# Projection stage of a hybrid diffusion block: weight halves moved off GpSimd, jobs and sums reordered

**Profile.** The page is one execution under the profiler, slowest core; times in us unless marked ns, Lnnn a source line. Parts: engine busy times, 40 slices in busy tenths (PEclk is TensorE's granted clock), DMA queues, the critical chain, the costliest instruction groups (busy, mean ns, idle before and its releaser), DMA issues. The chain is left out here.

```text
span 2219.2 us, 27216 instructions; the slowest of 8 cores (2195.6 to 2219.2 us)
## 1 busy us (share of the span) xinstructions
PE 1646.2 (74%) x10350; PEld 1451.5 (65%) x10350; DVE 1377.4 (62%) x2001; ACT 898.8 (41%) x1501; POOL 1000.0 (45%) x613
## 2 busy tenths in 40 slices
PE   6787777777859666665178898888888687787876
PEld 3447666666748555553067887887887586676775
DVE  1542445555427888888435655665656374998886
ACT  3311333333334444444335555554454246333333
POOL 0106444444338666662145655555555131454443
PEclk9888888888979888887579999999999697888887
DMA  7643212221132111100223003012000362444441
GB/s 243 211 137 105 74 64 74 79 79 60 41 118 83 51 54 50 48 29 8 72 76 101 12 11 96 15 41 68 13 15 1 93 209 78 152 152 161 152 162 67
DMA packets 68192, 186.03 MB, mean 84 GB/s; under 512 B 10544, under 2 KB 33200, under 8 KB 64864
## 3 DMA queue, kind: packets, MB, share of 16 engines
q1 hardware_dynamic: 57696, 158.05, 22.6%
q10 hardware_dynamic: 10368, 26.25, 3.3%
HBM read 162.69 MB, written 21.58 MB: 83 GB/s over the span
## 5 line engine op out<-in xcount | busy, mean ns | idle before, releaser
L1306 POOL TENSOR_TENSOR d_am<-d_at,d_level 128x512 fp32r<-128x512 f32 (+1 forms) x224 | 257.8, 1167 | 309.9 <-PE d_ps_x L1398 178.3
L1871 POOL TENSOR_TENSOR m_w_lo<-m_raw,m_w_hi 128x1024 fp32r<-128x1024 f32 x76 | 186.1, 2465 | 254.7 <-ACT m_w_hi L1866 254.5
L1552 DVE TENSOR_TENSOR d_tt<-d_tt,d_ps_x 128x512 fp32r<-128x512 f32 (+1 forms) x192 | 123.8, 651 | 174.1 <-PE d_ps_x L1407 172.7
L619 PE MATMUL p_ps_d<-u_hi,p_w_hi 128*128 128x396 f32 (+3 forms) x640 | 199.9, 312 | 11.4 <-POOL p_w_lo L518 11.4
L619 PE MATMUL p_ps_d<-u_hi,p_w_lo 128*128 128x396 f32 (+3 forms) x640 | 197.4, 308 | 0.0
L619 PE MATMUL p_ps_d<-u_lo,p_w_hi 128*128 128x396 f32 (+3 forms) x640 | 196.5, 307 | 0.0
L921 PE MATMUL l_ps_g<-l_xc,l_wg 128*128 128x512 f32 (+1 forms) x192 | 89.2, 624 | 124.9 <-ACT l_r L1056 124.9
L1714 ACT ACTIVATE d_ut<-d_ps_u 128x512 fp32r<-128x512 f32 (+1 forms) x192 | 107.4, 571 | 183.5 <-PE d_ps_u L1412 176.7
L1709 ACT ACTIVATE d_xs<-d_ps_x 128x512 fp32r<-128x512 f32 (+1 forms) x224 | 124.9, 573 | 118.2 <-PE d_ps_x L1398 97.5
L909 PE MATMUL l_ps_d<-u_hi,l_w_hi 128*128 128x256 f32 (+3 forms) x448 | 137.9, 308 | 21.3 <-POOL l_w_lo L518 15.2
L1407 PE MATMUL d_ps_x<-d_xs,d_ut 128*128 128x256 f32 x720 | 125.2, 299 | 38.0 <-ACT d_xs L1709 37.0
(11 more groups left out here) (330 smaller groups left out, 4925.5 us busy)
## 6 DMA issues: line engine op xcount, KB each, us to landing
m_raw<-in_w_up SPq DMA_DIRECT2D x64, 512.0 KB, 3.5
p_raw<-in_w_in SPq DMA_DIRECT2D x32, 512.0 KB, 3.6
l_raw<-in_w_in SPq DMA_DIRECT2D x32, 512.0 KB, 3.6
m_raw<-in_w_down SPq DMA_DIRECT2D x32, 512.0 KB, 3.5
a_ada_w<-in_w_ada SPq DMA_DIRECT2D x14, 1024.0 KB, 9.2
m_raw<-in_w_merge SPq DMA_DIRECT2D x24, 512.0 KB, 4.7
g_ada_w<-in_w_ada SPq DMA_DIRECT2D x10, 1024.0 KB, 10.4
d_rbt<-decay_scratch SPq DMA_DIRECT2D x60, 128.0 KB, 4.2
```

What stands on the lines that cost most here:

```text
L619: mm = e.matmul(ps_d[no % 3][:, 0:width], wt[:, slot, k, :], u[:, k, c0:c0 + width], start=(i == 0), stop=(i == 3 * KT - 1))
L1306: e.tensor_tensor(by_two(am[half][:, l % 2], n), by_two(at[half], n), spread(level_mask[:, s:s + n // 2, l, :]), ALU.mult).then_inc(am_ok[ ...
L1552: e.tensor_tensor(tt[half][:, 0:n], tt[half][:, 0:n].bitcast(F32), of4(ps_x[half])[:, 0:n], ALU.add).then_inc(tt_ok[half], 1)
L1871: e.tensor_tensor(w.lo[:, slot], w.raw[:, slot], w.hi[:, slot].bitcast(F32), ALU.subtract).then_inc(w.lo_ok[slot], 1)
```

**Old kernel.**

- median of 3 runs: 2220.73 us (2220.53 to 2248.31)
- span of the profiled execution, slowest core: 2219.2 us
- spans of the eight cores: 2195.6 to 2219.2 us
- TensorE busy over the span: 1646.2 us (74%)
- VectorE, ScalarE, GpSimd busy over the span: 1377.4, 898.8, 1000.0 us
- mean granted TensorE clock: 0.865 on the slowest core
- first product of `project`: 184.6 us
- first instruction of the next stage, `rg_lru`: 644.1 us

**Task.**

```python
u = modulate(rmsnorm(h, g_pre_mix[l]), m_c[0], m_c[1], m_x[0], m_x[1], n_ctx)
q, k, v, z, a, b, xl, yl, mg = jnp.split(u @ w_in[l], split_at, axis=-1)
...
qkv = jax.nn.silu(seg_dwconv1d(jnp.concatenate([q, k, v], axis=-1), w_conv, n_ctx, DN_CONV // 2))
q, k, v = jnp.split(qkv.astype(f32), 3, axis=-1)
heads = lambda t: t.reshape(B, T, DN_HEADS, DN_HEAD_DIM)
q = l2norm(heads(q)) * DN_HEAD_DIM ** -0.5
k = l2norm(heads(k))
v = heads(v)
...
o = rmsnorm(o, onorm) * jax.nn.silu(heads(z).astype(f32))
```

**Patch.**

- GpSimd has no work left in `project`. ScalarE makes the high half of each weight by a copy (`high_weight`), VectorE the low half (`low_weight`). Both make four tiles ahead of the job that uses them (`AHEAD = w.slots - 1`); the number of slots, five, stays.
- The order of the jobs in a head is keys, queries, z, values. The sums of squares are made after values instead of after z.
- VectorE's order per head: convolve values of the head before, normalise its keys and queries, a low half, copy its value rows, convolve keys, a low half, convolve queries, a low half, square queries, a low half.
- ScalarE's order: logarithms of the head before (queries and keys together), first key group, exponentials (queries and keys together), second key group, Silu of values of the head before, and so on; the square of keys is ScalarE's now (`ACT.Square`). Queries are stored with the keys, value rows separately.
- The semaphores of the taps, of the convolutions and of Silu are separate for keys and values. The matmuls of each job, the tiles, the loads and the other stages are the same.

```diff
+def high_weight(e, w, n, mm_ok, products):
+    slot, raw = n % w.slots, n % w.raw_slots
+    e.wait_ge(w.loaded[raw], 16 * (n // w.raw_slots) + 16)
+    wait(e, mm_ok, products)
+    e.activation(w.hi[:, slot], w.raw[:, raw], ACT.Copy).then_inc(w.hi_ok[slot], 1)
+
+def low_weight(e, w, n):
+    slot, raw = n % w.slots, n % w.raw_slots
+    e.wait_ge(w.hi_ok[slot], n // w.slots + 1)
+    e.tensor_tensor(w.lo[:, slot], w.raw[:, raw], w.hi[:, slot].bitcast(F32), ALU.subtract).then_inc(w.lo_ok[slot], 1)
...
+        AHEAD = w.slots - 1
...
-        KINDS = ("k", "v", "q", "z")
+        KINDS = ("k", "q", "z", "v")
...
-        @block.gpsimd
-        def _(e):
-            def square_keys(h):
...
-                e.tensor_tensor(nt[:], cv[:, 0], cv[:, 0], ALU.mult).then_inc(sq_ok, 1)
-            for n, (kind, h) in enumerate(JOBS):
-                split_weight(e, sh, w, n, mm_ok, products_of(n - w.slots))
-                if kind == "k" and h:
-                    square_keys(h - 1)
-            square_keys(HEADS - 1)
...
                 if kind == "k" and h:
                     after_keys(h - 1)
-                if kind == "z":
+                if kind == "v":
                     query_sums(h)
                     key_sums(h)
...
             for h in range(HEADS):
-                convolve(0, h)
+                n = 4 * h + AHEAD
+                if h:
+                    convolve(1, h - 1)
+                    normalise_keys(h - 1)
+                    normalise_queries(h - 1)
+                low(n)
                 if h:
                     copy_rows(h - 1)
-                convolve(1, h)
+                convolve(0, h)
+                low(n + 1)
                 convolve_queries(h)
-                normalise_keys(h)
-                normalise_queries(h)
+                low(n + 2)
+                square_queries(h)
+                low(n + 3)
...
+            def square_keys(h):
+                e.wait_ge(ksilu, h + 1)
+                wait(e, nrm, h)
+                e.activation(nt[:], cv[:, 0], ACT.Square).then_inc(sq_ok, 1)
...
             for h in range(HEADS):
-                evacuate("k", h)
+                n = 4 * h + AHEAD
+                if h:
+                    norm_logs(h - 1)
+                evacuate("k", h, 0)
+                if h:
+                    norm_powers(h - 1)
+                evacuate("k", h, 1)
+                if h:
+                    silu_values(h - 1)
+                high(n)
+                evacuate("k", h, 2)
+                if h:
+                    store_keys(h - 1)
+                evacuate("k", h, 3)
                 if h:
                     key_rows(h - 1)
+                evacuate("q", h, 0)
+                high(n + 1)
+                evacuate("z", h, 0)
+                if h:
+                    store_values(h - 1)
+                silu_queries(h)
+                evacuate("v", h, 0)
                 silu_keys(h)
-                evacuate("v", h)
-                if h:
-                    store_head(h - 1)
-                evacuate("q", h)
-                evacuate("z", h)
-                silu_values(h)
-                silu_queries(h)
-                query_norms(h)
-                key_norms(h)
-                store_keys(h)
+                square_keys(h)
+                high(n + 2)
+                evacuate("v", h, 1)
+                evacuate("v", h, 2)
+                high(n + 3)
+                evacuate("v", h, 3)
```

More of the change, by code:

```diff
@@ L559, in project @@
         ps_x = [ctx.enter_context(nc.psum_tensor(f"p_ps_x{i}", [P, 512], F32)) for i in range(SIDE_BANKS)]
-        mm_ok, evac, tap, conv_ok, silu_ok = (sem(f"p_{x}") for x in ("mm_ok", "evac", "tap", "conv_ok", "silu_ok"))
+        mm_ok, evac, ksilu, vsilu = (sem(f"p_{x}") for x in ("mm_ok", "evac", "ksilu", "vsilu"))
+        tap = [sem(f"p_tap_{x}") for x in "kv"]
+        conv_ok = [sem(f"p_conv_{x}") for x in "kv"]
         sq_ok, side_ps, side_ok, exp_ok, nrm = (sem(f"p_{x}") for x in ("sq_ok", "side_ps", "side_ok", "exp_ok", "nrm"))
@@ L571, in project @@
         PER_HEAD = 10
-        FIRST_GROUP = {"k": 0, "v": 4, "q": 8, "z": 9}
+        FIRST_GROUP = {"k": 0, "q": 4, "z": 5, "v": 6}
         group_no = lambda kind, h, g=0: h * PER_HEAD + FIRST_GROUP[kind] + g
@@ L648, in after_keys @@
                 to_rows("kr", h, kc)
-                e.wait_ge(silu_ok, 2 * h + 2)
+                e.wait_ge(vsilu, h + 1)
                 to_rows("vr", h, vc)
@@ L667, in convolve @@
                 j = 1 + which
-                last_group = group_no("kv"[which], h, 3)
-                e.wait_ge(evac, last_group + 1)
-                wait(e, (nrm, silu_ok)[which], (h, 2 * h)[which])
+                e.wait_ge(evac, group_no("kv"[which], h, 3) + 1)
+                if which == 0:
+                    wait(e, nrm, h)
+                else:
+                    wait(e, vsilu, h)
                 for t in range(W_CONV):
-                    no = (2 * h + which) * 3 + t
                     if t == 0:
-                        e.tensor_scalar(cv[:, which], pad[:, which, 0:CVN], taps(0, j, h), None, ALU.mult).then_inc(tap, 1)
+                        e.tensor_scalar(cv[:, which], pad[:, which, 0:CVN], taps(0, j, h), None, ALU.mult).then_inc(tap[which], 1)
                     else:
-                        e.wait_ge(tap, no)
+                        e.wait_ge(tap[which], 3 * h + t)
                         e.scalar_tensor_tensor(out=cv[:, which], in0=pad[:, which, t:t + CVN], scalar=taps(t, j, h), in1=cv[:, which],
-                                               op0=ALU.mult, op1=ALU.add).then_inc(conv_ok if t == W_CONV - 1 else tap, 1)
+                                               op0=ALU.mult, op1=ALU.add).then_inc(conv_ok[which] if t == W_CONV - 1 else tap[which], 1)
             def normalise_keys(h):
@@ L700, in convolve_queries, with square_queries @@
                                                op0=ALU.mult, op1=ALU.add).then_inc(qtap, 1)
+            def square_queries(h):
                 e.wait_ge(qsilu, h + 1)
+                wait(e, qnrm, h)
                 e.tensor_tensor(qn[:], qcv[:], qcv[:], ALU.mult).then_inc(qsq, 1)
@@ L716, in copy_rows, with low @@
                     e.tensor_copy(vrow[:, lo:hi], src).then_inc(side_ok, 1)
-            for h in range(HEADS):
-                convolve(0, h)
+            def low(n):
+                if n < len(JOBS):
+                    low_weight(e, w, n)
+            for n in range(AHEAD):
+                low(n)
+            for h in range(HEADS):
+                n = 4 * h + AHEAD
[3 more added lines that the diff above has]
+                    normalise_queries(h - 1)
+                low(n)
                 if h:
                     copy_rows(h - 1)
-                convolve(1, h)
+                convolve(0, h)
+                low(n + 1)
                 convolve_queries(h)
-                normalise_keys(h)
-                normalise_queries(h)
+                low(n + 2)
+                square_queries(h)
+                low(n + 3)
+            convolve(1, HEADS - 1)
+            normalise_keys(HEADS - 1)
+            normalise_queries(HEADS - 1)
             copy_rows(HEADS - 1)
@@ L729, in _ @@
         def _(e):
[L730 to L749, removed]
@@ L751, in silu_keys, with evacuate @@
-            def silu_keys(h):
-                e.wait_ge(conv_ok, 2 * h + 1)
-                e.activation(cv[:, 0], cv[:, 0], ACT.Silu).then_inc(silu_ok, 1)
+            def evacuate(kind, h, g):
+                c0, width = GROUPS_OF[kind][g]
+                no = group_no(kind, h, g)
+                e.wait_ge(mm_ok, no + 1)
+                src = ps_d[no % 3][:, 0:width]
+                if kind == "z":
+                    wait(e, z_out, 16 * h)
+                    e.activation(zs[:], src, ACT.Silu).then_inc(evac, 1)
+                    e.wait_ge(evac, no + 1)
+                    e.dma_start(sh.z_d[h], zs[:]).then_inc(z_out, 16)
+                    return
+                if kind == "q":
+                    wait(e, qtap, W_CONV * h)
+                    dst = qpad[:]
+                else:
+                    which = "kv".index(kind)
+                    wait(e, conv_ok[which], h)
+                    dst = pad[:, which, c0:c0 + width]
+                e.activation(dst, src, ACT.Copy).then_inc(evac, 1)
@@ L755, in silu_values @@
+            def silu_keys(h):
+                e.wait_ge(conv_ok[0], h + 1)
+                e.activation(cv[:, 0], cv[:, 0], ACT.Silu).then_inc(ksilu, 1)
+            def square_keys(h):
+                e.wait_ge(ksilu, h + 1)
+                wait(e, nrm, h)
+                e.activation(nt[:], cv[:, 0], ACT.Square).then_inc(sq_ok, 1)
             def silu_values(h):
-                e.wait_ge(conv_ok, 2 * h + 2)
+                e.wait_ge(conv_ok[1], h + 1)
                 if h:
@@ L761, in silu_values @@
                     x = e.activation(dst, src, ACT.Silu)
-                x.then_inc(silu_ok, 1)
```

(10 more changed lines are left out.)

17 lines of the change are left out of this document (11 added, 6 removed).

**Effect.** Faster: a run takes 5.8% less time than it did.

The changed kernel takes 2090.64 us in the median (5 runs, 2088.3 to 2141.53) against 2220.53 before; the ratio is 0.942 with a 95% interval of 0.9405 to 0.9433. Predicted were 2092 and a range of 2077 to 2128.

The account below looks back on a forecast made before the run. TensorE's pause at the queries' sums was taken to bound the projection stage. Heads of 39.7 us plus both ends finish it at 514.6 instead of 644.1; 2220.7 - 129.5 = 2091.2, stated as 2092, range 2077 to 2128.

Parts of the forecast that it names:

- The bound: Projection stage: TensorE's wait for normalised queries at their sums of squares, 107.2 us in 8 times, sets the time.
- Both faults: Projection stage: values' convolution lies between the end of z and the sums, and GpSimd makes it twice as long.
- GpSimd slows VectorE: Projection stage: three convolution taps take 10.75 us while GpSimd splits a weight, 4.84 while it is idle.
- The loop, 39.7: Projection stage: TensorE waits nowhere inside the loop, so a head takes 39.7 us instead of 56.3.
- The slack, 3.2 at the sums: End of a head: square of queries is ready at 33.9 us, sums want it at 37.1, 3.2 to spare.
- The logarithms in the loop: Start of a head: ScalarE's logarithms for the head before end at 1.7 us at the latest.
- slack at the transposes: Transposes at 14.6 us of a head want keys (9.6) and values (12.1): 2.5 us to spare.
- The ends: Projection stage: start 2.5 us earlier; after the last sums 3.5 to the last exponential, then 11.8 to the next stage.
- The table load: ScalarE: a load costs 1.28 us without drain; draining of 1.38 per switch would add 2.8 in the tail, 2095.
- Rival 1: Projection loop: a ScalarE-VectorE chain reaches the sums 2 to 5 us too late per head, 2108 to 2132; chance 0.22.
- Rival 2: Projection loop: clock reduced under unbroken work on all cores, costing 28 to 74 us, 2120 to 2166; chance 0.10.
- Rivals 3 and 4: Projection stage: VectorE slow without GpSimd, 2220 to 2226, chance 0.03; TensorE at lower clock through the loop, 2410, chance 0.02.

Follow-up runs that it names:

- e1: Kernel before with only the weight halves moved from GpSimd to ScalarE and VectorE, old job order kept: 2163.2 us, ratio 0.973.
- e2: Changed kernel with both weight halves back on GpSimd, new order kept: 2117.6 us, ratio 0.955.
- e3: Changed kernel with 60 extra GpSimd products that nobody reads or waits for: 2171.1 and 2229.2 us in two runs, no ratio.
- e10: Changed kernel with 30 extra GpSimd products that nobody reads or waits for: 2136.0 us, ratio 0.957.
- e5: Changed kernel with five extra VectorE products (6.2 us) ahead of each square of queries: 2141.7 us, ratio 0.960.
- e4: Changed kernel with two extra VectorE products (2.5 us) ahead of each square of queries: 2088.8 us, ratio 0.939.
- e7: Changed kernel with two weight tiles in flight instead of four: 2128.0 us, ratio 0.960.
- e9: Changed kernel with RG-LRU's weight halves on ScalarE and VectorE and its two GpSimd products per turn on VectorE too: 1990.5 us, ratio 0.896.
- e11: Changed kernel with RG-LRU's weight halves on ScalarE and VectorE, and all last-stage low halves on VectorE: 1937.6 us, ratio 0.869.

**Why the prediction was right, point by point.**

- **The bound.** The pause at the queries' sums was the stage's loss; it is gone, and nothing took its place inside the loop. Shown by the waits and windows of after. Both faults named in the prediction count: e1 and e2 remove one each, and each leaves a pause.
- **GpSimd slows VectorE.** Argued in the prediction from a few rows; shown by e3 and e10, where the load has no dependency. The price of the taps, 1.6, was met (1.59); the low half too (1.226 predicted, 1.225).
- **The loop, 39.7.** It is 39.4: the sums take 2.45 (336.78 to 339.23), not 2.6, and the rest is rounding.
- **The slack, 3.2 at the sums.** Met: 3.5 by e5, and e4 shows that 2.5 us more cost nothing.
- **The logarithms in the loop.** "1.7 at the latest" was too early: counted from the start of keys at 339.23 they end at 2.4 (core 4, 339.24 + 2.42 = 341.66). The slack at the transposes took it up.
- **The ends.** At the start 2.4 instead of 2.5. The tail's term was mis-sized: I let one logarithm follow the last sum and put 3.5 us up to the last exponential; it is 5.0 (core 7: sums end 494.49, exponential 499.48). ScalarE reads the key sums one after the other from 494.16 to 496.57, since its table is ready only at 493.59. The rest of the tail took 11.4, not 11.8. On core 7, over eight heads, the loop was reckoned 2.3 too long and the tail 1.1 too short; 331.3 us came out for the stage against 332.5 (182.1 to 514.6). So part of the closeness of the total, 2090.6 against 2092, is luck: two errors of opposite sign.
- **The table load.** The switches in the tail show 1.28 us each and the activation 0.01 to 0.02 behind. By the 1.38 us of draining that the Trainium skill, "ScalarE: Activation LUTs", section "What ACT_TABLE_LOAD costs", adds to a load, the tail would have been 2.8 longer; the measurement is against it here.
- **Rival 1** did not come, but e2 shows its chain with the other first link (the value group behind Silu of queries), and e5 and e7 show that my price for it was too low: waits of 2.7 and 3.3 us cost 4.2 and 4.9.
- **Rival 2** did not decide the median, and I argued it away too easily: "no stretch I read stays there" was true of one execution. Stretches at 0.81 stand in e3 and e5. Its price was too high: at 0.81 a head takes 44.6 us against 39.4 (e3), so eight heads would cost 42 us and not 74. The stretches bear on a rule: the Trainium skill, "TensorE: Matmul & The Clock Gate", section "Part 1: The HAM clock gate (the "warmup" mystery)", names a level (13/16) that this chip does show, 0.81 in the rows, yet in the profiled execution of the changed kernel all eight cores were fully busy from 220 to 490 us at 1.00, and three of the other four have the same mean clocks, 0.88 to 0.89. What decides between the two was not tried.
- **Rivals 3 and 4** are out for this kernel: its taps take 1.59 us without GpSimd, and its clock is 1.00 in every window of the loop behind the first.

**What to carry to other kernels.**

Before counting how busy GpSimd is, compare one VectorE operation of the same shape beside it and without it: here the taps took 2.2 times as long beside GpSimd's "free" splitting. Moving 1 us and 1.2 us of work per tile to the other engines bought 67.6 us of the stage by itself and 25.8 on top of the new order; in RG-LRU, where nothing else was changed, it bought 100 us, and the low halves of the last stage 69. Look as hard at the order: with the values last in a head, their convolution no longer stands ahead of the sums, and the new orders bought 102.8 us of the stage with the halves still on GpSimd. Price a pause of TensorE of 2.7 to 5 us with 1.5 to 3 us on top, for what follows it at the lower clock (e5, e7, e1), though not every pause has this price. And once the move has taken the bound away from VectorE, stop: the next operation moved (e9) brought nothing.

**What the runs showed of the hardware that was not expected.**

- Small first taps suffer most. Before, the second first tap of 128 columns in the last stage took 2129 ns on average, its twin 405; without GpSimd's work (e11) the two take 282 and 342 ns. Beside GpSimd's load the queries' first tap of 256 columns took 2.43 us (e3, 279.19) against 0.35.
- A granted clock that stays at 0.81 under full work, in windows of 2 us too (e5, core 4, 300 to 310 us; e3, core 0, 400 to 404): on cores 4 and 5 in e5, with cores 6 and 7 of the same die at 0.94 to 1.00, and on six cores for over 100 us in e3. So a number between 0.50 and 1.00 is not always a mean over time at the two levels. On one die of e10, 0.91 is a mean over time, but of 0.81 and 1.00 (core 0, windows of 2 us from 300 to 312). At 1.00 and 0.81 the same head takes 39.4 and 44.6 us (e3, z at 433.09 and 477.73): 1.13 times as long, where the clock's ratio is 1.23.
